# A streaming encoder layer on one core: forms of x1, low parts of the rows and slots of the down-projection begin at other bytes of a partition

## The chip, the cores and the metric

The kernel runs on one core of a Trainium2 chip. The metric is the device time of the whole program in microseconds; the median of three runs is compared.

## What is computed

One layer over 512 prompt rows and 32 rows of a continuing stream, 544 columns in all, in float32 with a model width of 2048:

```python
z = rmsnorm(x, g_attn) @ w_in                # 2048 -> 4608: queries, keys, values, memory queries, RNN
o_a, o_m, o_b = band attention, cross-attention into 256 memory tokens, causal conv + RG-LRU
x = x + concatenate([o_a, o_m, o_b]) @ w_out # 2048 -> 2048
up = rmsnorm(x, g_ffn) @ w_up                # 2048 -> 12288
up, f_conv_new = causal_dwconv(up, f_conv_past, conv_f_w, conv_f_b)   # width 3
val, gt = jnp.split(up, 2, axis=-1)
x = x + (jax.nn.gelu(gt) * val) @ w_down     # 6144 -> 2048
```

Besides `x`, keys, values and the last rows of each convolution are returned. `f_conv_new` (the last two rows of `up` of both groups) is what the kernel keeps in `f_last`.

## The kernel before, in words

**Numbers.** Each float32 operand of the large products is split into a high part of reduced precision (fp32r) and the fp32r rest, the low part. A product is then three matmuls: high weights by high rows, high weights by low rows, low weights by high rows. ACT writes the high parts, DVE the low ones.

**Layout.** Channels lie on the 128 partitions, the 544 rows along each partition. A matmul takes 128x128 weights and streams 272 columns (`HALF`), 1088 bytes of a partition.

**First stages (0 to 783 us).** `w_in` and `w_out` are multiplied in units of 96 matmuls: 16 tiles k, for each w_high by `xh` and `xl` for both halves, and w_low by `xh` for both halves (lines 2321, 2322 and 2324). `xh` and `xl` hold 16 tiles of 544 float32 each; the split weights stand in `wh` and `wl`. The out-projection is the last of it.

**Up-projection (783 to about 1800 us).** 48 cells g, one for two tiles of 128 of the 12288 outputs. Each cell is one step of a Strassen-like scheme with seven products p, each over 8 tiles k: 7 x 8 x 3 = 168 matmuls (lines 2688, 2689 and 2690 in `multiply`, which are w_high by high, w_high by low and w_low by high). The steady order on PE is 5, 6, 1 of the next cell, 7, 2 of the next cell, 4, 3. The moving operand of a product is a pair of forms (high, low) that stays in place for all 48 cells: `b_forms` at `overlay` for products 1, 2, 3, and `t1` to `t4` at `x_at` for 5, 6, 7, 4, over the bytes that `xh` and `xl` had. A form is 8 x 1088 = 8704 bytes, 34 times 256. The weights of a product stand in one of three slots of `ring_h` and `ring_l`, over `wh` and `wl`; a tile of weights is 512 bytes.

**Down-projection (about 1800 to 2309 us).** 32 cells of 7 x 6 x 3 = 126 matmuls on the same three lines. The forms of its operand are written to DRAM during the up-projection and read back into ten slots (`slot_at`), each with high part `fh` and behind it `fl`, 6528 bytes later, which is 25.5 times 256. The products use the slots in turn.

**Side work.** Per product, DVE and ACT make the combination of weights and split it (`ring_h` line 1403, `ring_l` line 1995); line 1467 copies 4 values of each up tile to `f_last`, which one DMA stores at cell 56 (line 892). SP issues the weight loads behind semaphores.

**Bytes.** The whole of SBUF is taken: `overlay + 6 * form` ends exactly at the top. From the sizes, with `rows` at byte 16512: `x_at` is 51328 and `wh_at` 137344, `wl_at` 153728, all 128 past a multiple of 256; `overlay` is 177120, 224 past one. So every `t` form, high and low, and `xh` and `xl` begin at 128 (modulo 256), like every tile of weights; every `b` form begins at 224. A step of k adds 64 (modulo 256). The slots of the down-projection have high 128 and low 0, but those at `overlay` 224 and 96.

Of the kernel before, what the change touches and what calls it, by code (L numbers as in the profile page):

```python
# [40 lines left out]
FT = D_FF // P  # L41
CB, CF = 4, 3
K8 = KT // 2
# [24 lines left out]
X1_UPPER = 4  # L68
T4_FIRST = 6
WARM = 11  # L70


PAR = {}
# [55 lines left out]
def encoder(nc, xT, memT, cache_kT, cache_v, cache_mkT, cache_mv, params, rel_table, w_in,  # L129
            w_mem_kv, w_rg_a, w_rg_i, w_out, w_up, w_down,  # L130
            yT, kT_out, vT_out, mkT_out, mvT_out, b_conv_out, b_h_out, f_conv_out):
    with ExitStack() as ctx:
        def sb(name, shape, dt=F32):
            return ctx.enter_context(nc.sbuf_tensor(name, shape, dt))
# [10 lines left out]
        def here():  # L145
            return -(-nc.sbuf_base // 32) * 32

        rows_at = here()
        rows = sb("rows", [P, KT, ROWS])
        x_at = here()  # L150
        xh = sb("xh", [P, KT, ROWS], F32R)
        xl = sb("xl", [P, KT, ROWS], F32R)
        raw_at = here()
        raw = sb("raw", [P, 2, 16 * P])
        wh_at = here()
# [5 lines left out]
        eps = sb("eps", [P, 1])  # L161
        zero = sb("zero", [P, 1])
        mean_rows = sb("mean_rows", [P, P])
        f_last = sb("f_last", [P, 2 * FT, 4])
        overlay = nc.sbuf_base

        def place(cursor, name, shape, dt=F32):

# [50 lines left out]
        def over(name, shape, offset, dt=F32):  # L219
            return nc.alloc_sbuf_tensor_at(name, shape, dt, offset=offset)  # L220
# [17 lines left out]
        assert 4 * 10 * P <= 4 * (2 * RT * P + ROWS + 2 * (CB - 1))  # L238

        form = K8 * HALF * 4  # L240
        assert overlay + 6 * form <= nc.sbuf_top, nc.sbuf_top - overlay


        b_forms = over("b_forms", [P, 3, 2, K8, HALF], overlay, F32R)
        bh, bl = b_forms[:, :, 0], b_forms[:, :, 1]
        s1_first = over("s1_first", [P, K8 * P], overlay + 5 * form)
        sum1 = over("sum1", [P, ROWS], overlay + 5 * form + 4 * K8 * P)
        sq1 = over("sq1", [P, ROWS], overlay + 5 * form + 4 * K8 * P + 4 * ROWS)
        t3h, t3l, t2h, t2l, t1h, t1l, t4h, t4l = (
            over(f"t{n}", [P, K8, HALF], x_at + n * form, F32R) for n in range(8))  # L250


        quarter = [over("pair0", [P, 4, K8 * P], raw_at), over("pair1", [P, 4, K8 * P], rows_at)]
# [8 lines left out]
        assert u_at + 24 * HALF + 4 * (3 * up_w + 2 * cv_w) <= rows_at + KT * ROWS * 4  # L262
# [16 lines left out]
        stage = [over("stage0", [P, 2, ROWS], rows_at + 16 * K6 * P),  # L279
                 over("stage1", [P, 2, ROWS], x_at + 5 * slot_size)]  # L280
        y_rest = over("y_rest", [P, 2, ROWS], u_at + slot_size)
        assert u_at + slot_size + 8 * ROWS <= rows_at + KT * ROWS * 4 and 5 * slot_size + 8 * ROWS <= 8 * form

        xc, ga, gi, dec, tan = (rows[:, n, :] for n in range(5))
        q_m = [rows[:, 5, :], rows[:, 7, :]]
# [286 lines left out]
        def _(sp):  # L572
# [266 lines left out]
            for g in range(CELLS - 1):  # L839
                first = PROD * ((g - FT + PAIRS_D) // PAIRS_D)  # L840
                left = -1 if g >= CELLS - PAIRS_D else (FT + PAIRS_D * CHUNKS - 1 - g) % PAIRS_D
                enters = left if g < FT else -1
                nears = left if g >= FT else -1
                if nears == 1 and g > FT + PAIRS_D:
                    load_form(first + 2)
                if g == FT + 5:
                    store_forms(FT - 1)
                refill(g, 0)
                if enters == 0 and g == FT - 1:
                    load_form(2)  # L850
                    load_form(3)
                    refill(g, 3)
                    load_form(4)
                    load_form(5)
                    refill(g, 2)
                    refill(g, 1)
                    load_form(6)
                elif nears == 0:
                    load_form(first + 5)
                    refill(g, 2)  # L860
                    load_form(first + 6)
                    refill(g, 3)
                    refill(g, 1)
                else:
                    refill(g, 2)
                    if g == FT - 2:
                        load_form(0)
                    refill(g, 3)
                    if nears == 1:
                        load_form(first + 3)  # L870
                    if g % 2 and 3 <= g < FT:
                        store_forms(g - 2)
                    if g == FT - 2:
                        load_form(1)
                    refill(g, 1)
                if g == FT + 1:
                    store_forms(FT - 3)
                elif g % 2 and g < FT - 1:
                    store_b11(g - 1)
                if nears == 1:  # L880
                    load_form(first + 4)
                if nears in (3, 4) and g > FT + PAIRS_D:
                    load_form(first + 4 - nears)
                if g in (FT + 2, FT + 3):
                    load_form(first + g - FT - 2)
                if g == FT + 2:
# [25 lines left out]
            sp.wait_ge(small_out, 16 * 3)  # L912
# [136 lines left out]
        def _(act):  # L1049
# [312 lines left out]
            def hi_x1(k):  # L1362

                f, n = form_of(k)
                act.wait_ge(tile_read, U_OUT + k + 1)
                if f:
                    nc.scalar.mul(bh[:, 2, n, :], rows[:, k, HALF:ROWS], col("g_ffn", k)).then_inc(b22_hi, 1)
# [4 lines left out]
                nc.scalar.mul(bh[:, f, n, :], rows[:, k, 0:HALF], col("g_ffn", k)).then_inc(x1_hi, 1)  # L1372

            def scale_x1(k):

# [79 lines left out]
            def tap_f(i, gate):  # L1455
# [6 lines left out]
                if i == 0 and gate:  # L1462
# [4 lines left out]
                nc.scalar.copy(f_last[:, tile, :].rearrange("p (c n) -> p c n", c=2), lasts  # L1467
                               ).then_inc(f_kept, 1)
                nc.scalar.activation(conv, buf[:, CF - 1:up_w], ACT.Identity,
                                     bias=col("conv_f_b", tile),  # L1470
# [28 lines left out]
            hi_op(5, 0)  # L1499
            n = K8 - 1  # L1500
            act.wait_ge(tile_read, U_OUT + last + 1)
            nc.scalar.mul(bh[:, 1, n, :], rows[:, last, 0:HALF], col("g_ffn", last)).then_inc(x1_hi, 1)
# [3 lines left out]
            nc.scalar.mul(bh[:, 2, n, :], rows[:, last, HALF:ROWS], col("g_ffn", last)).then_inc(b22_hi, 1)  # L1506
# [78 lines left out]
        def _(dve):  # L1585
# [392 lines left out]
            def lo_x1(k):  # L1978

                f, n = form_of(k)  # L1980
                dve.wait_ge(x1_hi, k + 1)
                v.scalar_tensor_tensor(bl[:, f, n, :], rows[:, k, 0:HALF], col("g_ffn", k),
                                       bh[:, f, n, :].bitcast(F32), ALU.mult, ALU.subtract
                                       ).then_inc(x1_lo, 1)

            def lo_t(n, dst, src, high):
# [142 lines left out]
            for m in range(KT - 3):  # L2129
# [10 lines left out]
                if m == K8 + 1:  # L2140
# [53 lines left out]
            v.tensor_tensor(bl[:, 2], rows[:, K8:KT, HALF:ROWS], bh[:, 2].bitcast(F32), ALU.subtract  # L2194
                            ).then_inc(b22_lo, 1)
            lo_op(3, 0)
            dve.wait_ge(t_lo, 7)
# [116 lines left out]
        def _(pe):  # L2314
# [340 lines left out]
            def multiply(p, i):  # L2655
# [20 lines left out]
                else:  # L2676
                    out = {2: y_bank, 5: q_bank, 3: q_bank}.get(p, x_bank)(i)
                if i < FT:
                    high, low = {1: (bh[:, 0], bl[:, 0]), 2: (bh[:, 1], bl[:, 1]), 3: (bh[:, 2], bl[:, 2]),
                                 5: (t1h, t1l), 6: (t2h, t2l), 7: (t3h, t3l), 4: (t4h, t4l)}[p]  # L2680
# [103 lines left out]
```

## Time and profile before

| what | value |
|---|---|
| median of 3 runs | 2312.46 us (2312.43 to 2312.79) |
| span of the profiled execution | 2310.7 us |
| PE busy | 2303.2 us, 18000 matmuls |
| weight loads (PEld) busy | 2284.7 us |
| DVE busy | 1780.9 us, 77% |
| ACT busy | 1156.9 us, 50% |
| TensorE clock granted | full in every slice |

The profiled span is 1.8 us under the median of the runs. A matmul's recorded length (289 ns) is longer than the distance from its start to the next one's start, since matmuls overlap in the array. The time of a stretch is therefore the number of matmuls times the distance of their starts, which is called the gap below.

### The profile page before, as it was taken

What the parts mean: (1) busy time and instruction counts of PE and PEld (TensorE: products, weight loads), DVE (VectorE), ACT (ScalarE), POOL (GpSimd) and SP (SyncE); (2) the same over time, 40 slices, a digit from 0 to 9 for tenths busy, and PEclk for the clock granted to TensorE, in tenths of its full rate; (3) what the DMA queues carried; (4) which work ended last, traced back from release to release, by engine and by line L of the source; (5) the groups of instructions that cost most, each with busy time, mean ns of one, the idle gap of its engine ahead of it and who ended that gap; (6) DMA issues with size and microseconds to landing.
All of it is one profiled execution on the core that took longest, in us unless ns stands there. A gap on an engine that the chain in (4) does not pass through costs nothing.

```text
span 2310.7 us, 44975 instructions
## 1 busy us (share of the span) xinstructions
PE 2303.2 (100%) x18000; PEld 2284.7 (99%) x18000; DVE 1780.9 (77%) x2410; ACT 1156.9 (50%) x1885; POOL 307.2 (13%) x258
## 2 busy tenths in 40 slices
PE   9999999999999999999999999999999999999999
PEld 8999999999999999999999999999999999999999
DVE  6788667665424888888888888888888988786876
ACT  4566454454322555555555455545555555454543
POOL 5100000000112111111121121111211110000000
PEclk9999999999999999999999999999999999999999
DMA  9522333332533434434343344343434678687864
GB/s 295 150 83 78 110 90 89 106 89 83 176 102 115 113 111 133 120 116 137 112 141 117 118 126 127 111 140 111 139 116 146 174 198 208 157 206 161 214 146 102
DMA packets 479142, 309.87 MB, mean 134 GB/s; under 512 B 10841, under 2 KB 457177, under 8 KB 478953
## 3 DMA queue, kind: packets, MB, share of 16 engines
q1 hardware_dynamic: 470520, 289.97, 42.6%
q0 software_dynamic: 8432, 17.27, 4.6%
q8 instruction: 132, 2.16, 0.4%
q14 instruction: 58, 0.47, 0.1%
HBM read 255.79 MB, written 53.51 MB: 134 GB/s over the span
## 4 chain that ended last, share of the span: by engine, by line
PE 63%; DVE 3%; issue 1%; ACT 0%; DMA 0%; DVEq 0%; ACTq 0%
PE out L2688 21%; PE out L2690 21%; PE out L2689 21%; DVE ring_l L1995 1%; DVE fl L2229 0%; DVE t L1988 0%; ACT ring_h L1403 0%; DVE pair L2022 0%; DVE s_buf L2005 0%; DVE out L2093 0%; DVE pair L2029 0%; DMA out_yT<-rows 0%; ACT t L1382 0%; DVE rows L2159 0%; DVE rows L2176 0%
## 5 line engine op out<-in xcount | busy, mean ns | idle before, releaser
L1995 DVE TENSOR_TENSOR ring_l<-pair,ring_h 128x1024 fp32r<-128x1024 f32 (+1 forms) x384 | 455.7, 1187 | 178.2 <-ACT ring_h L1403 178.1
L1403 ACT CAST ring_h<-pair 128x1024 fp32r<-128x1024 f32 (+1 forms) x384 | 383.0, 998 | 321.9 <-DVE pair L2022 228.0
L2688 PE MATMUL out<-t,ring_h 128*128 128x272 f32 x1536 | 443.8, 289 | 1.1 <-DVE ring_l L1995 0.6
L2690 PE MATMUL out<-t,ring_l 128*128 128x272 f32 x1536 | 444.1, 289 | 0.0
L2321 PE MATMUL out<-xh,wh 128*128 128x272 f32 x1600 | 442.7, 294 | 0.0
L2689 PE MATMUL out<-t,ring_h 128*128 128x272 f32 x1536 | 441.9, 288 | 0.0
L2322 PE MATMUL out<-xl,wh 128*128 128x272 f32 x1600 | 431.5, 288 | 0.0
L2688 PE MATMUL out<-fh,ring_h 128*128 128x272 f32 x1344 | 387.6, 288 | 2.3 <-DVE ring_l L1995 1.6
L2690 PE MATMUL out<-fh,ring_l 128*128 128x272 f32 x1344 | 387.5, 288 | 0.0
L2689 PE MATMUL out<-fl,ring_h 128*128 128x272 f32 x1344 | 386.3, 287 | 0.0
L2324 PE MATMUL out<-xh,wl 128*128 128x272 f32 x1600 | 331.8, 289 | 0.0
L2688 PE MATMUL out<-b_forms,ring_h 128*128 128x272 f32 x1152 | 331.7, 288 | 0.0
L2689 PE MATMUL out<-b_forms,ring_h 128*128 128x272 f32 x1152 | 330.6, 287 | 0.0
L2690 PE MATMUL out<-b_forms,ring_l 128*128 128x272 f32 x1152 | 330.0, 286 | 0.0
L2321 PEld LDWEIGHTS out<-xh,wh 128*128 128x128 f32 x1600 | 301.6, 188 | 2.1
L2322 PEld LDWEIGHTS out<-xl,wh 128*128 128x128 f32 x1600 | 301.0, 188 | 0.7
L2688 PEld LDWEIGHTS out<-t,ring_h 128*128 128x128 f32 x1536 | 289.2, 188 | 2.1 <-issue 1.7
L2689 PEld LDWEIGHTS out<-t,ring_h 128*128 128x128 f32 x1536 | 289.1, 188 | 0.0
L2690 PEld LDWEIGHTS out<-t,ring_l 128*128 128x128 f32 x1536 | 288.6, 188 | 0.0
L2688 PEld LDWEIGHTS out<-fh,ring_h 128*128 128x128 f32 x1344 | 253.4, 189 | 4.0 <-DVE fl L2229 2.0
L2689 PEld LDWEIGHTS out<-fl,ring_h 128*128 128x128 f32 x1344 | 252.9, 188 | 0.0
L2690 PEld LDWEIGHTS out<-fh,ring_l 128*128 128x128 f32 x1344 | 252.6, 188 | 0.0
(287 smaller groups left out, 3960.2 us busy)
## 6 DMA issues: line engine op xcount, KB each, us to landing
pair<-in_w_up SPq DMA_DIRECT2D x192, 512.0 KB, 3.9
raw<-in_w_in SPq DMA_DIRECT2D x36, 1024.0 KB, 5.5
pair<-in_w_down SPq DMA_DIRECT2D x64, 384.0 KB, 4.5
pair_d<-in_w_down SPq DMA_DIRECT2D x64, 384.0 KB, 4.5
h_forms<-fb SPq DMA_DIRECT2D x24, 816.0 KB, 6.0
fr<-h_forms SPq DMA_DIRECT2D x24, 816.0 KB, 6.7
out_yT<-stage POOLq DMA_DIRECT2D x31, 544.0 KB, 7.8
raw<-in_w_out SPq DMA_DIRECT2D x16, 1024.0 KB, 5.9
```

The source lines that it names most:

```text
L1403: nc.scalar.copy(ring_h[:, n % 3, 0:width(i)], weight_of(p, i)).then_inc(op_hi, 1)
L1995: v.tensor_tensor(ring_l[:, n % 3, 0:w], weight_of(p, i), ring_h[:, n % 3, 0:w].bitcast(F32), ALU.subtract).then_inc(op_lo, 1)
L2321: mm(dst, w_high, hs, start=first, stop=False)
L2322: mm(dst, w_high, ls, start=False, stop=False)
L2324: ins = mm(dst, w_low, hs, start=False, stop=last)
L2688: mm(out, w_high, high[:, k, :], start=opens and k == 0, stop=False, skip_group_check=True)
L2689: mm(out, w_high, low[:, k, :], start=False, stop=False, skip_group_check=True)
L2690: ins = mm(out, w_low, high[:, k, :], start=False, stop=k == tiles - 1, skip_group_check=True)
```

## The change

Nothing is added to or taken from the arithmetic. The bytes at which operands begin are changed:

- `x_at` is rounded up to a multiple of 256 (51456). `xl` begins 128 bytes later than before behind `xh`. The room of both grows to 70080 bytes, so that `raw`, `wh` and `wl` move up by 448 bytes: `wh_at` 137792, `wl_at` 154176, both 64 (modulo 256).
- `overlay` is rounded up to a multiple of 256 (176128). To find the room, `eps` and `zero` share one tile and `f_last` (1536 bytes) leaves its place: its first 52 tiles go behind `kept_c`, the other 44 behind `ub`. Two DMAs store it in place of one.
- The six `b` forms are moved by 0, 128, 160, 224, 272 and 400 bytes, the eight `t` forms (t3h, t3l, t2h, t2l, t1h, t1l, t4h, t4l) by 0, 64, 80, 80, 112, 112, 176 and 304.
- The slots of the down-projection are moved so that each begins at 0 or 128 (modulo 256).

```diff
+B_FIRST = (0, 128, 160, 224, 272, 400)
+T_FIRST = (0, 64, 80, 80, 112, 112, 176, 304)
+X_ROOM = 320
...
-        x_at = here()
-        xh = sb("xh", [P, KT, ROWS], F32R)
-        xl = sb("xl", [P, KT, ROWS], F32R)
+        x_at = -(-here() // 256) * 256
+        xh = nc.alloc_sbuf_tensor_at("xh", [P, KT, ROWS], F32R, offset=x_at)
+        xl = nc.alloc_sbuf_tensor_at("xl", [P, KT, ROWS], F32R, offset=x_at + 4 * KT * ROWS + 128)
+        sb("x_room", [P, (x_at - here() + 8 * KT * ROWS + X_ROOM) // 4])
...
-        overlay = nc.sbuf_base
+        overlay = -(-nc.sbuf_base // 256) * 256
...
+        def form_at(name, first):
+
+            lead = first % 32 // 4
+            t = over(name, [P, lead + K8 * HALF], first - 4 * lead, F32R)
+            return t[:, lead:].rearrange("p (k n) -> p k n", k=K8)
...
+        b_forms = [form_at(f"b{n}", overlay + n * form + B_FIRST[n]) for n in range(6)]
+        bh, bl = b_forms[0::2], b_forms[1::2]
...
         t3h, t3l, t2h, t2l, t1h, t1l, t4h, t4l = (
-            over(f"t{n}", [P, K8, HALF], x_at + n * form, F32R) for n in range(8))
+            form_at(f"t{n}", x_at + n * form + T_FIRST[n]) for n in range(8))
...
+        f_last = [over("f_last0", [P, F_SPLIT, 4], wl_at + 12 * K8 * P + 12 * HALF),
+                  over("f_last1", [P, 2 * FT - F_SPLIT, 4], u_at + 24 * HALF + 4 * (3 * up_w + 2 * cv_w))]
...
-        slot_at = [overlay, overlay + slot_size, x_at + 3 * slot_size, x_at + 2 * slot_size, x_at,
-                   x_at + slot_size, x_at + 4 * slot_size, overlay + 2 * slot_size,
-                   overlay + 3 * slot_size, u_at]
+        slot_at = [overlay, overlay + slot_size + 128, x_at + 3 * slot_size + 128, x_at + 2 * slot_size + 128,
+                   x_at, x_at + slot_size, x_at + 4 * slot_size + 256, overlay + 2 * slot_size + 256,
+                   overlay + 3 * slot_size + 256, u_at]
...
-                    sp.dma_start(f_conv_out, f_last[:]).then_inc(small_out, 16)
+                    sp.dma_start(f_conv_out[:, 0:F_SPLIT, :], f_last[0][:]).then_inc(small_out, 16)
+                    sp.dma_start(f_conv_out[:, F_SPLIT:, :], f_last[1][:]).then_inc(small_out, 16)
```

## Rows read from the trace of the kernel before

**Rows 1.** The page: busy time by engine, and the forty slices.

```profile
PE 2303.2 (100%) x18000; PEld 2284.7 (99%) x18000; DVE 1780.9 (77%) x2410; ACT 1156.9 (50%) x1885; POOL 307.2 (13%) x258
...
PEclk9999999999999999999999999999999999999999
```

**Rows 2.** Waits of PE, whole span: who waited for whom, us, times, longest.

```profile
PE out L2688 <- DVE ring_l L1995: 2.3, 6, 1.3
...
PE out L2688 <- DVE fl L2229: 0.3, 1, 0.3
```

**Rows 3.** Stretches: width, busy us and count (x) of PE, PEld, DVE, ACT, POOL.

```profile
834.64:1761.58 926.94, 926.94 (x7395) 926.94 (x7394) 799.40 (x1013) 480.74 (x793) 172.30 (x132) 1.00 0.41 124
1870.20:2296.58 426.38, 426.38 (x3405) 426.32 (x3403) 336.29 (x404) 216.91 (x318) 36.09 (x30) 1.00 0.72 175
1803.24:1870.20 66.96, 64.90 (x507) 63.49 (x505) 58.57 (x72) 35.44 (x55) 7.64 (x7) 1.00 0.63 166
...
575.40:780.00 204.60, 204.60 (x1626) 204.60 (x1625) 90.76 (x92) 66.02 (x76) 39.34 (x29) 1.00 0.42 126
```

**Rows 4.** PE groups by line and form: busy us and mean ns.

```profile
L2690 PE MATMUL out<-t,ring_l 128*128 128x272 f32 x1536 | 444.1, 289 | 0.0
...
L2690 PE MATMUL out<-fh,ring_l 128*128 128x272 f32 x1344 | 387.5, 288 | 0.0
...
L2324 PE MATMUL out<-xh,wl 128*128 128x272 f32 x1600 | 331.8, 289 | 0.0
...
L2690 PE MATMUL out<-b_forms,ring_l 128*128 128x272 f32 x1152 | 330.0, 286 | 0.0
```

**Rows 5.** Timeline of PE, cell 20: start us, length us; first matmul of each product.

```profile
1213.84 0.29 PE L2688 MATMUL out<-t,ring_h 128*128 128x272 f32 x1
...
1216.86 0.29 PE L2688 MATMUL out<-t,ring_h 128*128 128x272 f32 x1
...
1219.89 0.29 PE L2688 MATMUL out<-b_forms,ring_h 128*128 128x272 f32 x1
...
1222.88 0.29 PE L2688 MATMUL out<-t,ring_h 128*128 128x272 f32 x1
...
1225.90 0.29 PE L2688 MATMUL out<-b_forms,ring_h 128*128 128x272 f32 x1
...
1228.90 0.29 PE L2688 MATMUL out<-t,ring_h 128*128 128x272 f32 x1
...
1231.91 0.29 PE L2688 MATMUL out<-b_forms,ring_h 128*128 128x272 f32 x1
...
1234.91 0.29 PE L2688 MATMUL out<-t,ring_h 128*128 128x272 f32 x1
```

**Rows 6.** The same in the down-projection, products 4, 3 and the next 5.

```profile
2086.90 0.29 PE L2688 MATMUL out<-fh,ring_h 128*128 128x272 f32 x1
...
2089.14 0.29 PE L2688 MATMUL out<-fh,ring_h 128*128 128x272 f32 x1
...
2091.42 0.29 PE L2688 MATMUL out<-fh,ring_h 128*128 128x272 f32 x1
```

**Rows 7.** The same in the out-projection.

```profile
576.78 0.28 PE L2322 MATMUL out<-xl,wh 128*128 128x272 f32 x1
576.90 0.28 PE L2321 MATMUL out<-xh,wh 128*128 128x272 f32 x1
577.02 0.29 PE L2322 MATMUL out<-xl,wh 128*128 128x272 f32 x1
577.14 0.29 PE L2324 MATMUL out<-xh,wl 128*128 128x272 f32 x1
```

**Rows 8.** DVE groups by line and form: busy us and mean ns, then idle before.

```profile
L1995 DVE TENSOR_TENSOR ring_l<-pair,ring_h 128x1024 fp32r<-128x1024 f32 x288 | 362.8, 1260 | 128.7 <-ACT ring_h L1403 128.5
```

**Rows 9.** Instructions on the tile f_last.

```profile
L1467 ACT COPY f_last<-ub x96: 193/194/196, 820.5 to 1863.1; 128x4 f32<-128x4 f32 x96
L892 SPq DMA_DIRECT2D out_f_conv<-f_last x1: 542/542/542, 1945.6 to 1945.6; - x1
...
DMA to landing us min/median/max: 5.7/5.7/5.7
```

More of the change, by code:

```diff
@@ L70 @@
 WARM = 11
+F_SPLIT = 52
+B_FIRST = (0, 128, 160, 224, 272, 400)
+T_FIRST = (0, 64, 80, 80, 112, 112, 176, 304)
+X_ROOM = 320
 PAR = {}
@@ L160, in encoder @@
         rstd = sb("rstd", [P, 2, HALF])
-        eps = sb("eps", [P, 1])
-        zero = sb("zero", [P, 1])
+        eps_and_zero = sb("eps_and_zero", [P, 2])
+        eps, zero = eps_and_zero[:, 0:1], eps_and_zero[:, 1:2]
         mean_rows = sb("mean_rows", [P, P])
-        f_last = sb("f_last", [P, 2 * FT, 4])
-        overlay = nc.sbuf_base
+        overlay = -(-nc.sbuf_base // 256) * 256
         def place(cursor, name, shape, dt=F32):
@@ L240, in encoder @@
         form = K8 * HALF * 4
[L241 to L248, printed above, removed]
+        def form_at(name, first):
+            lead = first % 32 // 4
+            t = over(name, [P, lead + K8 * HALF], first - 4 * lead, F32R)
+            return t[:, lead:].rearrange("p (k n) -> p k n", k=K8)
+        assert overlay + 6 * form + B_FIRST[-1] <= nc.sbuf_top, nc.sbuf_top - overlay
+        b_forms = [form_at(f"b{n}", overlay + n * form + B_FIRST[n]) for n in range(6)]
+        bh, bl = b_forms[0::2], b_forms[1::2]
+        s1_first_at = overlay + 5 * form + -(-B_FIRST[-1] // 32) * 32
+        s1_first = over("s1_first", [P, K8 * P], s1_first_at)
+        sum1 = over("sum1", [P, ROWS], s1_first_at + 4 * K8 * P)
+        sq1 = over("sq1", [P, ROWS], s1_first_at + 4 * K8 * P + 4 * ROWS)
         t3h, t3l, t2h, t2l, t1h, t1l, t4h, t4l = (
-            over(f"t{n}", [P, K8, HALF], x_at + n * form, F32R) for n in range(8))
+            form_at(f"t{n}", x_at + n * form + T_FIRST[n]) for n in range(8))
+        assert T_FIRST[-1] <= X_ROOM
         quarter = [over("pair0", [P, 4, K8 * P], raw_at), over("pair1", [P, 4, K8 * P], rows_at)]
@@ L261, in encoder @@
         ub = over("ub", [P, 3 * up_w + 2 * cv_w], u_at + 24 * HALF)
-        assert u_at + 24 * HALF + 4 * (3 * up_w + 2 * cv_w) <= rows_at + KT * ROWS * 4
+        f_last = [over("f_last0", [P, F_SPLIT, 4], wl_at + 12 * K8 * P + 12 * HALF),
+                  over("f_last1", [P, 2 * FT - F_SPLIT, 4], u_at + 24 * HALF + 4 * (3 * up_w + 2 * cv_w))]
+        assert 12 * K8 * P + 12 * HALF + 16 * F_SPLIT <= 8 * 16 * P
+        assert u_at + 24 * HALF + 4 * (3 * up_w + 2 * cv_w) + 16 * (2 * FT - F_SPLIT) <= rows_at + KT * ROWS * 4
         val_at, gate_at = (0, up_w), 2 * up_w
@@ L279, in encoder @@
         stage = [over("stage0", [P, 2, ROWS], rows_at + 16 * K6 * P),
-                 over("stage1", [P, 2, ROWS], x_at + 5 * slot_size)]
+                 over("stage1", [P, 2, ROWS], x_at + 5 * slot_size + 256)]
         y_rest = over("y_rest", [P, 2, ROWS], u_at + slot_size)
-        assert u_at + slot_size + 8 * ROWS <= rows_at + KT * ROWS * 4 and 5 * slot_size + 8 * ROWS <= 8 * form
+        assert u_at + slot_size + 8 * ROWS <= rows_at + KT * ROWS * 4 and 5 * slot_size + 256 + 8 * ROWS <= 8 * form + X_ROOM
         xc, ga, gi, dec, tan = (rows[:, n, :] for n in range(5))
@@ L911, in _ @@
             sp.wait_ge(v_out, 16 * HA)
-            sp.wait_ge(small_out, 16 * 3)
+            sp.wait_ge(small_out, 16 * 4)
             sp.wait_ge(y_out[0], 16 * (CELLS - FT) // 2)
@@ L1366, in hi_x1 @@
                 if f:
-                    nc.scalar.mul(bh[:, 2, n, :], rows[:, k, HALF:ROWS], col("g_ffn", k)).then_inc(b22_hi, 1)
+                    nc.scalar.mul(bh[2][:, n, :], rows[:, k, HALF:ROWS], col("g_ffn", k)).then_inc(b22_hi, 1)
                 if k == 0:
@@ L1371, in hi_x1 @@
                     act.wait_ge(small_out, 16 * 2)
-                nc.scalar.mul(bh[:, f, n, :], rows[:, k, 0:HALF], col("g_ffn", k)).then_inc(x1_hi, 1)
+                nc.scalar.mul(bh[f][:, n, :], rows[:, k, 0:HALF], col("g_ffn", k)).then_inc(x1_hi, 1)
             def scale_x1(k):
@@ L1466, in tap_f @@
                 lasts = ub[:, n:n + 2 * (DEC + CF - 1)].rearrange("p (c n) -> p c n", c=2)[:, :, 0:CF - 1]
-                nc.scalar.copy(f_last[:, tile, :].rearrange("p (c n) -> p c n", c=2), lasts
+                nc.scalar.copy(f_last[tile >= F_SPLIT][:, tile % F_SPLIT, :].rearrange("p (c n) -> p c n", c=2), lasts
                                ).then_inc(f_kept, 1)
@@ L1501, in _ @@
             act.wait_ge(tile_read, U_OUT + last + 1)
-            nc.scalar.mul(bh[:, 1, n, :], rows[:, last, 0:HALF], col("g_ffn", last)).then_inc(x1_hi, 1)
+            nc.scalar.mul(bh[1][:, n, :], rows[:, last, 0:HALF], col("g_ffn", last)).then_inc(x1_hi, 1)
             act.wait_ge(tile_ready, U_END)
@@ L1505, in _ @@
             hi_t(t2h[:, 0:T4_FIRST, :], rows[:, 0:T4_FIRST, 0:HALF])
-            nc.scalar.mul(bh[:, 2, n, :], rows[:, last, HALF:ROWS], col("g_ffn", last)).then_inc(b22_hi, 1)
+            nc.scalar.mul(bh[2][:, n, :], rows[:, last, HALF:ROWS], col("g_ffn", last)).then_inc(b22_hi, 1)
             act.wait_ge(sums_x1, last)
@@ L1981, in lo_x1 @@
                 dve.wait_ge(x1_hi, k + 1)
-                v.scalar_tensor_tensor(bl[:, f, n, :], rows[:, k, 0:HALF], col("g_ffn", k),
-                                       bh[:, f, n, :].bitcast(F32), ALU.mult, ALU.subtract
+                v.scalar_tensor_tensor(bl[f][:, n, :], rows[:, k, 0:HALF], col("g_ffn", k),
+                                       bh[f][:, n, :].bitcast(F32), ALU.mult, ALU.subtract
                                        ).then_inc(x1_lo, 1)
@@ L2193, in _ @@
             dve.wait_ge(means_ready, N_X1ROWS + 1)
-            v.tensor_tensor(bl[:, 2], rows[:, K8:KT, HALF:ROWS], bh[:, 2].bitcast(F32), ALU.subtract
+            v.tensor_tensor(bl[2][:], rows[:, K8:KT, HALF:ROWS], bh[2][:].bitcast(F32), ALU.subtract
                             ).then_inc(b22_lo, 1)
@@ L2678, in multiply @@
                 if i < FT:
-                    high, low = {1: (bh[:, 0], bl[:, 0]), 2: (bh[:, 1], bl[:, 1]), 3: (bh[:, 2], bl[:, 2]),
+                    high, low = {1: (bh[0], bl[0]), 2: (bh[1], bl[1]), 3: (bh[2], bl[2]),
                                  5: (t1h, t1l), 6: (t2h, t2l), 7: (t3h, t3l), 4: (t4h, t4l)}[p]
```

## The prediction

> **What bounds the kernel now.** Read the page first: PE is busy 2303.2 of 2310.7 us and the clock is granted in full in all forty slices [rows 1]. Then PE's waits: over the whole span those on the weight splits come to 2.3 us, those on the forms of the down-projection to 0.3 us [rows 2]. So the end is set by PE's own stream, and nothing that another engine does faster can bring a measurable gain. What is left is the distance from one matmul's start to the next (the gap). The recorded length of 286 to 289 ns is the same for every form [rows 4] and says nothing of it, since matmuls overlap. The stretches do: a stretch counts the matmuls that touch it, about 2 more than start in it. In the up-projection 926.94 us hold 7395 - 2 = 7393 gaps of 125.4 ns; in the down-projection 426.38 us hold 3403 of 125.3 ns; in the out-projection 204.60 us hold 1624 of 126.0 ns [rows 3]. All of them stream 272 columns at the full clock; 272 / 2.4 GHz is 113.3 ns. So some 12 ns of each gap, close to a tenth of the kernel (about 17,000 x 12 ns = 204 us), is neither columns nor a wait on a semaphore.
>
> **Does that part depend on bytes?** This is what the change turns on, and the trace of before can be asked. In one cell the first matmuls of the products stand at 1213.84 (product 5), 1216.86 (6), 1219.89 (1), 1222.88 (7), 1225.90 (2), 1228.90 (4), 1231.91 (3) and 1234.91 [rows 5]. Products 5, 6, 7 and 4, whose forms begin at 128 (modulo 256), take 3.02, 3.03, 3.02 and 3.01 us for 24 matmuls, 125.8 ns each. Products 1, 2 and 3, whose forms begin at 224, take 2.99, 3.00 and 3.00 us, 124.9 ns each. The instructions have the same shape, weights from the same ring and the same three lines; only the forms differ, and with them their bytes. In the down-projection two products in a row of one cell, slots 9 and 0, take 2.24 us (high at 128, low at 0) and 2.28 us (224 and 96) for 18 matmuls: 124.4 and 126.7 ns [rows 6]. These are the levels between which the rows move a whole product: 124.4 at best, 126.7 at worst. They do not give a rule: 224 is the better start in one stage and the worse in the other, where low parts lie elsewhere. Single gaps lie wider: three in a row of 0.12 us stand in the out-projection [rows 7].
>
> Here a rule of the Trainium skill speaks against the change. SBUF — State Buffer, "Who interferes with whom", says that TensorE has two independent read ports, one for the moving operand and one for weight loads, and that it never waits on anyone. By that rule the byte at which an operand begins can cost nothing, and the sum would be 0. The difference of the products in rows 5 and 6 does not agree with it, unless the place in the cell makes it and not the byte.
>
> **The change part by part.**
> - *Forms of the up-projection (8064 matmuls, 48 x 168).* Weights go from 128 to 64 (modulo 256), and the pairs (high, low) from (128, 128) or (224, 224) to: product 1 (0, 128), 2 (160, 224), 3 (16, 144), 5 (112, 112), 6 (80, 80), 7 (0, 64), 4 (176, 48). None of these pairs stands in a row of before, and four products (3, 4, 5, 6) begin 16 past a multiple of 32, as no form of before does. The cost per matmul is bounded by the levels above: from 125.4 to 124.4 it is 1.0 x 8064 = 8.1 us gained, from 125.4 to 126.7 it is 10.5 us lost. I take the gain: before, the four products in which high part, low part and weights all begin on the same byte are slower than the three in which they don't [rows 5], and after it no high part begins where the weights do. Below 124.4 nothing is excluded; half way to 0.12 us [rows 7] is 122.2 ns, and would be 3.2 x 8064 = 25.8 us gained. I keep that as the far end.
> - *Slots of the down-projection (4032 matmuls).* High and low lie 128 apart in all, as in the faster product of rows 6, and the weights move by 64. 125.3 to 124.4 is 0.9 x 4032 = 3.6 us gained; the other bound, 126.7, 5.6 us lost. I take the gain, because it is the four slots at `overlay`, which hold the slow pair of rows 6, that lose their pair.
> - *Rows (xh, xl: 3 x 1600 matmuls, and 128 more at the end of the stage; 4928).* High and low were on the same byte as the weights and are 128 apart now. The gap is 126.0 ns [rows 3]. At 124.4 it is 7.9 us gained, at 126.7 3.4 us lost. In one unit the halves and tiles step over several starts already, so I take less than the whole, 1.0 ns, 4.9 us.
> - *Stretch between the stages.* From 1803.24 to 1870.20 us 505 gaps take 66.96 us, 132.6 ns each [rows 3]: about 3.6 us over the level, which is waiting on splits and forms. Faster matmuls don't shorten what DVE does there, so this stays. It is late next where PE gains.
> - *Cover by the other engines.* In the up-projection DVE is busy 799.40 of 926.94 us [rows 3], 2.9 us free in a cell of 21.07 us; a cell that is 168 x 1.0 ns = 0.17 us shorter, or even 0.54 us, doesn't use that up. The split of weights that PE would wait for takes 1.26 us per product against 3.0 us of PE [rows 8]. If that cover went, each split would delay PE by what it is late.
> - *f_last.* Same 96 copies of 194 ns on ACT, and one more DMA issue of 0.54 us on SP at 1945 us, landing in 5.7 us [rows 9]. Behind it on SP stand the weight loads of cell 58, which have more than a cell to land; PE never waits for a load there. Cost 0; if the cover were gone, 0.5 us. The merged `eps` and `zero`, and ACT and DVE reading forms at new bytes are costed at 0: they aren't on the path, and a form is read by them once in the up-projection.
>
> Sum: -8.1 - 3.6 - 4.9 = -16.6 us. Against the profiled execution 2310.7 - 16.6 = 2294.1 us; the runs lie 1.8 us above their profile, so 2295.9 us, rounded to 2296.
>
> **The rivals.**
> 1. *Bytes don't matter.* The products of rows 5 differ because of their place in the cell or of the bank that they write, and the average stays: 2312.5 us. For it speaks that 224 is fast in one stage and slow in the other, and that the rule quoted above has it so. Against it speaks that four products at different places of the cell and with different outputs take 3.02 us alike. The nearest form of it is that the new bytes are another mixture with the old average.
> 2. *High and low 128 apart is the wrong distance (the slower side).* Rows 6 show that distance twice: with the high part where the weights begin it gave 124.4 ns, with the high part 96 bytes behind them (slot 0) the worst level, 126.7. The change puts it everywhere: in products 1, 3 and 4, in all slots and between `xh` and `xl`, and now with the high part 64 or 192 behind the weights (208 and 112 in products 3 and 4), which no row shows. If all of these go to 126.7 and the rest stays, products 1 and 3 lose 1.8 x 2304 = 4.1 us, product 4 loses 0.9 x 1152 = 1.0, the slots 5.6 and the rows 3.4: 14.1 us, 2326.6 us. It decides as soon as the mean over these places lies over the old one by more than the other four products give back. For it: 96, the distance that was slow, is nearer to 64 and 112 than 0 is. Against it: the `b` forms of before also lie 96 behind the weights and are the faster ones [rows 5].
> 3. *More than the best level.* The pairs of the up-projection get to 122.2 ns, rows and slots to 124.4: 25.8 + 7.9 + 3.6 = 37.3 us, 2275 us. For it: single gaps of 0.12 us [rows 7]. Against it: no whole product of before comes near.
>
> **How the numbers follow.** Forecast (bytes matter and the new ones are better, 2284 to 2307): 0.50. Rival 3, under 2284: 0.16. Rival 1: 0.17. Rival 2 and its mixtures above 2317: 0.17. The predicted time is 2296 us. To hold 8 in 10, the range leaves out a tenth on either side: from 2275, the end of rival 3, to 2322, short of the whole price of rival 2 by a third. Both signs hold weight, but the faster cases hold most; their own range is 2275 to 2307. A measurement can tell 0.2% (4.6 us) from no change: faster 0.66, same 0.17, slower 0.17.
>
> **What would show each step.** Right: the up-projection from product 5 of cell 2 to that of cell 46 (926.94 us now) near 919.5 us, with products at 2.97 to 3.00 us; gaps of the out-projection near 125.0 ns and of the down-projection near 124.4; PE's waits under 5 us as now; DVE and ACT counts and means the same. Rival 1 shows the same sum of each cell, or products that keep their times with other bytes. Rival 2 shows products 1, 3 and 4, slots and rows at 126 ns or more and products 2, 5, 6 and 7 not. Wrong altogether would be waits of PE that grow, or an out-projection that moves while nothing else does.

## The result, and the profile after

| what | before | after |
|---|---|---|
| median | 2312.51 us (14 runs) | 2307.94 us (14 runs) |
| ratio, 95% interval | | 0.9981 (0.9973 to 0.9988) |
| span of the profiled execution | 2310.7 us | 2306.6 us |

The change makes the kernel 4.6 us (0.2%) faster. The forecast was a gain of 16.5 us. What bounds the kernel has not moved. The page of the changed kernel, busy time by engine and granted clock, stands against [rows 1]:

```profile
PE 2298.3 (100%) x18000; PEld 2280.0 (99%) x18000; DVE 1780.3 (77%) x2410; ACT 1157.2 (50%) x1885; POOL 307.5 (13%) x258
...
PEclk9999999999999999999999999999999999999999
```

The waits of PE over the whole span, against [rows 2]:

```profile
PE out L2706 <- DVE ring_l L2013: 2.4, 6, 1.3
...
PE out L2706 <- DVE fl L2247: 0.3, 1, 0.3
```

PE is 4.9 us less busy with the same 18000 matmuls, and its waits are what they were. So the difference lies in the gaps. The same four stretches as in [rows 3], each from the same matmul to the same matmul (the last is a stretch of equal length); line 2706 is now what line 2688 was:

```profile
831.86:1758.79 926.93, 926.93 (x7395) 926.93 (x7393) 798.73 (x1013) 480.92 (x793) 172.33 (x132) 1.00 0.41 124
1867.32:2292.50 425.18, 425.13 (x3405) 424.94 (x3403) 336.21 (x404) 217.25 (x318) 36.10 (x30) 1.00 0.71 176
1800.45:1867.32 66.87, 64.74 (x506) 63.41 (x505) 58.68 (x72) 35.16 (x55) 7.65 (x7) 1.00 0.64 166
575.00:779.60 204.60, 204.60 (x1635) 204.60 (x1634) 92.32 (x93) 67.63 (x76) 40.04 (x29) 1.00 0.42 125
```

Take width by count less 2, as before. In the out-projection more matmuls fit into 204.60 us: 1633 in place of 1624, a gap of 125.3 ns after 126.0. The steady down-projection takes 425.18 us after 426.38. The stretch between the stages takes 66.87 after 66.96. The up-projection takes 926.93 us where it took 926.94, and this is the large stage, with 44 cells in the stretch. Along the trace, the up-projection's stretch begins 2.8 us earlier (831.86 after 834.64), gives nothing, the stage change gives 0.1 us and the down-projection 1.2 us: together the 4.1 us of the span.

An unchanged sum doesn't mean that nothing happened in there. These are the first matmuls of the products 5, 6, 1, 7, 2, 4, 3 and the next 5 in cell 20, against [rows 5]:

```profile
1211.06 0.29 PE L2706 MATMUL out<-t,ring_h 128*128 128x272 f32 x1
...
1214.06 0.29 PE L2706 MATMUL out<-t,ring_h 128*128 128x272 f32 x1
...
1217.06 0.29 PE L2706 MATMUL out<-b,ring_h 128*128 128x272 f32 x1
...
1220.08 0.29 PE L2706 MATMUL out<-t,ring_h 128*128 128x272 f32 x1
...
1223.08 0.29 PE L2706 MATMUL out<-b,ring_h 128*128 128x272 f32 x1
...
1226.08 0.29 PE L2706 MATMUL out<-t,ring_h 128*128 128x272 f32 x1
...
1229.10 0.29 PE L2706 MATMUL out<-b,ring_h 128*128 128x272 f32 x1
...
1232.12 0.29 PE L2706 MATMUL out<-t,ring_h 128*128 128x272 f32 x1
```

Before, products 5, 6, 7 and 4 took 3.01 to 3.03 us and 1, 2, 3 took 2.99 to 3.00. Now 5, 6, 7 and 2 take 3.00 us, and 1, 4 and 3 take 3.02. Products 5, 6 and 7 got faster, 1 and 3 got slower, 2 and 4 kept their times to 0.01 us, and the sum is the same to 10 ns in 21 us. In the down-projection the two products of [rows 6] have changed places:

```profile
2083.55 0.29 PE L2706 MATMUL out<-fh,ring_h 128*128 128x272 f32 x1
...
2085.81 0.29 PE L2706 MATMUL out<-fh,ring_h 128*128 128x272 f32 x1
...
2088.05 0.29 PE L2706 MATMUL out<-fh,ring_h 128*128 128x272 f32 x1
```

Product 4 (slot 9, high part still at 128 and low at 0, but weights at 64) takes 2.26 us for 18 matmuls where it took 2.24, 125.6 ns. Product 3 (slot 0, now high 0 and low 128) takes 2.24 where it took 2.28, 124.4 ns. Slot 9 kept its own bytes; only the weights' bytes moved. The other five products of this cell went from 2.25 or 2.26 us to 2.24.

The side work, against [rows 9]:

```profile
L1485 ACT COPY f_last<-ub x96: 193/194/198, 817.7 to 1860.3; 128x4 f32<-128x4 f32 x96
L909 SPq DMA_DIRECT2D out_f_conv<-f_last x1: 542/542/542, 1942.8 to 1942.8; - x1
L910 SPq DMA_DIRECT2D out_f_conv<-f_last x1: 431/431/431, 1943.4 to 1943.4; - x1
```

The copies are unchanged, the second DMA adds 0.43 us on SP's queue, and nothing on PE follows from it.

### The profile page after: what moved, and what is told of

It reads as the page before. It is cut to its first block, busy times and chain, and to the rows that moved or that the text cites. A ratio compares the mean times of both kernels' runs of the same rounds, so it can differ in the third digit from the quotient of the medians.

```text
span 2306.6 us, 44976 instructions
## 1 busy us (share of the span) xinstructions
PE 2298.3 (100%) x18000; PEld 2280.0 (99%) x18000; DVE 1780.3 (77%) x2410; ACT 1157.2 (50%) x1885; POOL 307.5 (13%) x258
## 4 chain that ended last, share of the span: by engine, by line
PE 95%; DVE 3%; issue 1%; ACT 0%; DMA 0%; SPq 0%; DVEq 0%; ACTq 0%
PE out L2706 21%; PE out L2707 21%; PE out L2708 21%; PE out L2339 9%; PE out L2342 9%; PE out L2340 9%; PE out L2350 2%; PE out L2452 1%; DVE ring_l L2013 1%; DVE fl L2247 0%; PE out L2545 0%; PE out L2434 0%; ACT ring_h L1421 0%; DMA pair<-in_w_up 0%; DVE t L2006 0%
## 5 line engine op out<-in xcount | busy, mean ns | idle before, releaser
L2706 PE MATMUL out<-b,ring_h 128*128 128x272 f32 x1152 | 332.2, 288 | 0.0
L2707 PE MATMUL out<-b,ring_h 128*128 128x272 f32 x1152 | 332.2, 288 | 0.0
L2708 PE MATMUL out<-b,ring_l 128*128 128x272 f32 x1152 | 331.2, 287 | 0.0
```

What stands on the lines that cost most here:

```text
L2706: mm(out, w_high, high[:, k, :], start=opens and k == 0, stop=False, skip_group_check=True)
L2707: mm(out, w_high, low[:, k, :], start=False, stop=False, skip_group_check=True)
L2708: ins = mm(out, w_low, high[:, k, :], start=False, stop=k == tiles - 1, skip_group_check=True)
```

## The experiments

The question had two parts. Does a byte set the gap at all, or does something else hold the cell of the up-projection at 21.067 us? And if it does, which property of the byte? Every kernel below is the changed one with other starts, unless said otherwise. The stretch shown of the up-projection runs each time from the first matmul of product 5 in cell 2 to that of cell 46, 7392 gaps, so its width alone is to be read.

### e1, all the old bytes in the new code

```diff
+B_FIRST = (0,) * 6
+T_FIRST = (0,) * 8
+X_ROOM = 256
# and, in words:
+x_at, wh_at at 128 (modulo 256), overlay at 224, xl directly behind xh, the old slot_at
```

> The changed kernel (f_last in two gaps, merged eps and zero, forms cut one by one), but every operand of the large products begins at the same byte modulo 256 as in the kernel before. If the bytes alone make the difference: the kernel before's gaps in every stage (126.0 to 126.1 ns in the out-projection, 21.067 us per cell of the up-projection, 125.33 ns in the steady down-projection) and its time, a ratio of 1.000 within 0.001. If the moved rows of the convolution or their second DMA have a part in it, the down-projection or the end differs by up to 1 us.

Measured: 2312.69 us, a ratio of 1.000 (0.9991 to 1.0009). The stretches of up-projection, down-projection and out-projection:

```profile
834.43:1761.36 926.93, 926.93 (x7394) 926.93 (x7393) 799.54 (x1013) 480.95 (x793) 172.49 (x132) 1.00 0.41 124
1869.96:2296.57 426.61, 426.50 (x3404) 426.31 (x3403) 336.48 (x404) 217.25 (x318) 36.11 (x30) 1.00 0.71 175
575.40:780.00 204.60, 204.60 (x1626) 204.60 (x1625) 90.95 (x92) 65.80 (x75) 39.51 (x29) 1.00 0.42 125
```

Up- and out-projection are the kernel before, within 0.01 us and one gap: 926.93 us, and 1626 matmuls in 204.60 us. The down-projection takes 426.61 us after 426.38, and the whole is the same within 0.1%. So the moved `f_last`, its second DMA and the merged tile cost and bring nothing that shows; what the change does, it does by bytes. The weights of e1 lie 256 bytes further up than those of the kernel before (wh at 137600 after 137344), equal only modulo 256, and the gaps are the same.

### e2 and e3, one start for all forms

e2 is e1 with the t forms at 224 like the b forms:

```diff
-T_FIRST = (0,) * 8
+T_FIRST = (96,) * 8
```

> As e1, but the eight t forms begin at 224 (modulo 256) like the b forms, and xl 256 bytes later (no change modulo 256). Theory A (the byte makes the gap of a product): all seven products run at the 124.9 ns of the b products, a cell of the up-projection takes 168 x 124.86 ns = 20.98 us in place of 21.067, 4.2 us less over 48 cells. Theory B (something else holds the cell at 21.067 us, in both kernels alike, and bytes only move time between products): the cell stays at 21.067 us.

```profile
834.95:1761.00 926.05, 926.05 (x7394) 926.05 (x7393) 799.51 (x1013) 481.07 (x793) 172.85 (x132) 1.00 0.41 124
```

e3 has all forms of the changed kernel at byte 0, weights at 64:

```diff
-B_FIRST = (0, 128, 160, 224, 272, 400)
-T_FIRST = (0, 64, 80, 80, 112, 112, 176, 304)
+B_FIRST = (0, 0, 0, 0, 0, 0)
+T_FIRST = (0, 0, 0, 0, 0, 0, 256, 256)
```

> The changed kernel with all fourteen forms of the up-projection at byte 0 (modulo 256); weights stay at 64, rows and slots as changed. Theory A: the cell differs from 21.067 us, by up to 1% either way (bounds 124.4 and 126.7 ns: 20.90 to 21.29 us), and the other stages are those of the changed kernel. Theory B: 21.067 us again.

```profile
832.66:1764.88 932.22, 932.22 (x7395) 932.22 (x7394) 799.08 (x1013) 481.12 (x793) 172.34 (x132) 1.00 0.41 123
```

The whole is 2312.43 us in e2 and 2314.49 us in e3, one run each. The cell moves: 926.05 / 44 = 21.047 us in e2 (125.28 ns), 932.22 / 44 = 21.187 us in e3 (126.11 ns). Theory B falls. That before and after both have 21.067 us is then two mixtures with the same mean, a coincidence as far as these runs show. Theory A doesn't stand as written either. e2 should have had the 124.9 ns of the b products in all seven, and has 125.28. In e2 the b products have the very bytes that they had before, and only the t products between them have moved. So a product's gap in a mixture depends on its neighbours: in [rows 5] each b product stands behind a t product. Product 6 is the only one there behind a product that begins on its own byte (modulo 256), and its 3.03 us are e3's level (21.187 / 7 = 3.027 us).

### e6, the weights moved and not the forms

```diff
-X_ROOM = 320
+X_ROOM = 352
 (forms as in e3; moves wh and wl, and with them both rings, from 64 to 96)
```

> As e3 (all forms of the up-projection at byte 0), but the weights of every stage moved from 64 to 96 (modulo 256). Forms keep their bytes. If only the distance between form and weights counts: the distance is now 32 past a multiple of 64 as in e2, and each product takes the 125.28 ns of e2, a cell 21.047 us. If the byte of the form itself counts: 126.11 ns as in e3, 21.187 us.

```profile
831.50:1757.55 926.05, 926.05 (x7394) 926.05 (x7393) 798.94 (x1013) 481.34 (x793) 172.32 (x132) 1.00 0.41 124
1866.21:2297.00 430.79, 430.79 (x3404) 430.78 (x3403) 336.59 (x404) 217.29 (x318) 36.09 (x30) 1.00 0.71 173
575.00:779.60 204.60, 204.60 (x1638) 204.60 (x1637) 92.77 (x93) 67.97 (x76) 39.97 (x29) 1.00 0.41 125
```

926.05 us, the very number of e2, with the forms on the bytes of e3. So the weights' byte counts as well as the form's. e2 had forms at 224 and weights at 128, e6 has forms at 0 and weights at 96: other absolute bytes, and distances (byte of the form less byte of the weights) that are equal up to the steps of 64 that the tiles k make anyway. Product 6 before, at 128 over weights at 128, and e3, at 0 over weights at 64, agree in the same way. This speaks for the distance as what sets the gap, but does not prove it: few levels occur, and below e5 and e7, and e8 and e9, share one to 0.01 us with distances that differ. The whole takes 2314.18 us in one run, since the other stages follow the weights too, both ways: the down-projection rises to 430.79 us (126.6 ns; the changed kernel has 425.18), the out-projection falls to 204.60 / 1636 = 125.1 ns.

### e7 and e8, steps of 16 bytes

```diff
-B_FIRST = (0, 0, 0, 0, 0, 0)
-T_FIRST = (0, 0, 0, 0, 0, 0, 256, 256)
+B_FIRST = (16, 16, 16, 16, 16, 16)
+T_FIRST = (16, 16, 16, 16, 16, 16, 272, 272)   # e8: 48 and 304
```

> As e3, but all forms of the up-projection at byte 16 (modulo 256), weights at 64. If starts that are 16 past a multiple of 32 are worse than the others, the gap is over 126.11 ns; if they are another distance like the rest, it lies anywhere between 124.4 and 126.1 ns; if 16 bytes make no difference, it is 126.11 ns as in e3.

> As e3 and e7, with all forms of the up-projection at byte 48 (modulo 256), weights at 64: a distance of 16 short of a multiple of 64, where e3 is at 0 (126.11 ns), e7 at 16 past (125.00) and e2 at 32 (125.28). If the gap falls with being off a multiple of 64, it is below 125.3 ns again, a cell near 21.0 us. If the sign of the distance counts, it may lie up to 126.7 ns.

The up-projection and, of e7, the down-projection:

```profile
831.61:1755.61 924.00, 924.00 (x7395) 924.00 (x7393) 799.17 (x1013) 480.89 (x793) 172.34 (x132) 1.00 0.41 124
1864.14:2289.18 425.04, 425.04 (x3404) 424.94 (x3403) 336.30 (x404) 217.00 (x318) 36.10 (x30) 1.00 0.72 176
```

```profile
832.47:1760.58 928.11, 928.11 (x7395) 928.11 (x7393) 799.13 (x1013) 480.50 (x793) 172.15 (x132) 1.00 0.41 124
```

924.00 us (125.00 ns) at 16, 928.11 us (125.56 ns) at 48. With e3 and e6 this is a whole turn: 126.11 ns at a distance that is a multiple of 64, 125.00 at 16 past one, 125.28 at 32, 125.56 at 48. Sixteen bytes matter, 16 past and 16 short are not the same, and starts off a multiple of 32 are not the bad ones. e7 alone, with one start for all forms, is 2305.45 us in its single run, e8 is 2311.37 us in its own.

### e5 and e9, high and low part 128 apart everywhere

```diff
+high parts of all forms and slots at 0, low parts at 128 (modulo 256), by their order in memory:
+B_FIRST = (0, 128, 128, 256, 256, 384)
+T_FIRST = (0, 128, 128, 256, 256, 384, 384, 512)   # e9: each 16 more, weights 64 in both
-X_ROOM = 320
+X_ROOM = 576   # e9: 832; xl, wh and wl move up by 256 bytes, in e9 by 512
```

> The changed kernel, but every pair of forms and every slot has its high part at 0 and its low part at 128 (modulo 256), weights at 64: the distance at which the slots at `overlay` and `x_at` of the changed kernel show 124.44 to 124.5 ns. If the distances of high and low part from the weights alone set a product's gap, whatever the stage and the place: cell of the up-projection 168 x 124.5 = 20.92 us (7 us less over 48 cells than the changed kernel's 21.067), steady down-projection 15.69 us per cell, total about 2299 us. If the neighbours in the order of products or the stage decide, the cell stays within 21.0 to 21.2 us and the total within 2305 to 2313 us.

> As e5 (high and low parts 128 apart everywhere), with the forms of the up-projection 16 bytes later: high 16, low 144, weights 64. Expected from e5 and e7, which both give 125.00 ns by different means: if the two add, the gap is about 124.0 to 124.6 ns and a cell 20.83 to 20.93 us; if 125.0 is a floor of the stream, it stays at 125.0 and the cell at 21.00 us.

Measured: e5 2304.83 us, 0.9969 (0.9957 to 0.9981); e9 2312.18 us in one run. The up-projection and the down-projection of each, and a later part of the latter (from 1935 us in e5, from 2130 us in e9):

```profile
831.19:1755.19 924.00, 924.00 (x7394) 924.00 (x7393) 799.01 (x1013) 480.55 (x793) 171.97 (x132) 1.00 0.41 124
1863.64:2289.31 425.67, 425.15 (x3404) 424.77 (x3403) 336.27 (x404) 217.19 (x318) 36.11 (x30) 1.00 0.71 175
1935.00:2289.00 354.00, 354.00 (x2839) 354.00 (x2838) 274.01 (x332) 175.75 (x261) 26.46 (x22) 1.00 0.69 169
```

```profile
832.62:1760.72 928.10, 928.10 (x7394) 928.10 (x7393) 799.27 (x1013) 481.08 (x793) 172.46 (x132) 1.00 0.41 124
1869.18:2295.12 425.94, 424.08 (x3405) 423.52 (x3403) 336.29 (x404) 217.19 (x318) 36.10 (x30) 1.00 0.71 176
2130.00:2289.00 159.00, 159.00 (x1280) 159.00 (x1279) 123.69 (x149) 80.38 (x119) 12.03 (x10) 1.00 0.71 170
```

e5's up-projection has 125.00 ns, not the 124.5 that slot 0 shows in the down-projection of the changed kernel; e9 has 125.56. So a level seen in one stage doesn't carry over to another (8 tiles k in place of 6, among other things), and the two good moves, 16 bytes and 128 apart, don't add: at 128 apart the 16 bytes cost 0.56 ns where at 0 apart they brought 1.11. In e9 the weights also lie 256 bytes further up than in e5; between the kernel before and e1 that changed nothing.

### e10, rows and slots 16 bytes later as well

```diff
+xh, xl, fh, fl and fr begin 16 bytes later; the forms as in e7
```

> As e7, but rows (xh 16, xl 144) and slots (16 and 144, or 144 and 16) are also 16 bytes later, so that every moving operand of the large products lies 16 off a multiple of 64 from the weights. If the distance acts alike in every stage: the out-projection and the down-projection keep or better their 125.27 and 124.96 ns, in all 0 to 5 us less than e7. If not, one of these stages is slower and the total lies over e7's 2305.5 us.

Measured: 2311.74 us, 0.9996 (0.9987 to 1.0005).

```profile
834.47:1758.47 924.00, 924.00 (x7395) 924.00 (x7393) 799.48 (x1013) 480.95 (x793) 172.11 (x132) 1.00 0.41 124
1867.16:2294.78 427.62, 427.62 (x3405) 427.54 (x3403) 336.53 (x404) 217.17 (x318) 36.09 (x30) 1.00 0.72 175
575.00:779.60 204.60, 204.60 (x1627) 204.60 (x1627) 90.57 (x91) 65.95 (x75) 38.90 (x29) 1.00 0.42 126
```

The up-projection keeps its 924.00 us. The out-projection goes to 204.60 / 1625 = 125.9 ns and the down-projection to 427.62 us, 2.6 us more than e7. What is best for one stage is bad for the next.

### e11, the low parts of the rows back on the byte of the high ones

```diff
-        xl = ...(offset=x_at + 4 * KT * ROWS + 128)
+        xl = ...(offset=x_at + 4 * KT * ROWS + 256)
```

> The changed kernel with one part undone: xl begins 256 instead of 128 bytes later, so that xh and xl are on the same byte modulo 256 again, weights at 64. If distance alone counts, the in- and out-projection are back at the gaps of before (125.76 and 126.09 ns; their distance was a multiple of 64 and is one again), the up-projection begins 2.9 to 3.3 us later, at 783.5 to 784.2 us, and the other stages are those of the changed kernel. If the move of the weights made the gain of these stages, they stay at 125.07 and 125.27 ns.

Measured: 2309.36 us in one run.

```profile
832.79:1759.73 926.94, 926.94 (x7395) 926.94 (x7393) 798.79 (x1013) 480.98 (x793) 172.38 (x132) 1.00 0.41 124
575.00:779.60 204.60, 204.60 (x1635) 204.60 (x1634) 92.10 (x92) 66.98 (x76) 40.07 (x29) 1.00 0.42 125
```

The out-projection holds 1635 matmuls in 204.60 us, as in the changed kernel. The expectation of the old gaps fails: the 128 bytes between `xh` and `xl` are not what made the 0.7 ns there. The up-projection's stretch begins 0.9 us later than in the changed kernel, which is within the spread of kernels with equal bytes ahead of it. What is left of the change to the out-projection is the distance of `xh` from the weights, 0 before and 64 short now. That all multiples of 64 are alike holds for a form, whose tiles pass through all four; the rows step by 128 per tile and by 64 per half, in another order. That this order is the reason was not tried.

### e4, fewer columns

```diff
+                    n_c = HALF if k == 0 else 256
-                    mm(out, w_high, high[:, k, :], ...)
+                    mm(out[:, 0:n_c], w_high, high[:, k, 0:n_c], ...)   # and so the other two
```

> The changed kernel, but in up- and down-projection every matmul of the tiles k >= 1 streams 256 of its 272 columns (16 columns of each product get only the first tile's share; weight loads and the number of instructions stay). If the gap is set by streaming the columns, it falls by 16 / 2.4 GHz = 6.7 ns to about 118.5 ns, and a cell to about 20.1 us. If it is set by the issue of instructions or by the weight loads, it stays at 125 ns and the cell near 21.07 us.

This kernel leaves out 16 of the 272 columns in all tiles but the first of each product, in up- and down-projection, and takes 2258.49 us in one run. The up-projection, and five first matmuls (products 5, 6, 1, 7, 2 of a cell):

```profile
831.01:1723.25 892.24, 890.65 (x7394) 882.75 (x7393) 799.69 (x1013) 478.17 (x792) 193.39 (x132) 1.00 0.43 129
```

```profile
1196.36 0.29 PE L2707 MATMUL out<-t,ring_h 128*128 128x272 f32 x1
...
1199.38 0.36 PE L2707 MATMUL out<-t,ring_h 128*128 128x272 f32 x1
...
1202.33 0.30 PE L2707 MATMUL out<-b,ring_h 128*128 128x272 f32 x1
...
1205.19 0.29 PE L2707 MATMUL out<-t,ring_h 128*128 128x272 f32 x1
...
1208.03 0.29 PE L2707 MATMUL out<-b,ring_h 128*128 128x272 f32 x1
```

The idle time of the weight loads in the up-projection's stretch, and what happens ahead of product 6 of this cell:

```profile
PEld out L2707 <- issue: 9.5, 44, 0.8
```

```profile
1198.01 1.22 DVE L2013 TENSOR_TENSOR ring_l<-pair,ring_h 128x1024 fp32r<-128x1024 f32 x1 [1.17 <-ACT ring_h L1421]
...
1199.35 0.19 PEld L2707 LDWEIGHTS out<-t,ring_h 128*128 128x128 f32 x1 [0.18 <-issue]
```

Products 1 and 7 take 2.86 and 2.84 us; three of their 24 matmuls have 272 columns, so the others take (2.86 - 3 x 0.125) / 21 = 118.3 ns. The gap follows the columns: it is the stream that PE waits for, not the issue of instructions. 256 / 2.4 GHz is 106.7 ns, so the excess is still 12 ns. The cell falls by less: 892.24 / 44 = 20.28 us, where 21 x 125.4 and 147 x 118.3 ns make 20.02. Products 5 and 6 take 3.02 and 2.95 us. Once per cell, 44 times in the stretch, the weight loads stand idle, 9.5 us in all. In the cell shown this is ahead of product 6: the split of its weights ends at 1199.23 us, the load follows at 1199.35, and DVE had itself waited 1.17 us for ACT's high part. So a gain of 1 us per cell is more than the other engines cover.

### e12, the best parts together

```diff
+B_FIRST, T_FIRST as in e7
+slot_at: all at 0 (modulo 256), u_at + 128
```

> The best parts together: the forms of e7 (all at 16, weights 64: 125.00 ns), rows as changed (125.27 ns in the out-projection), and all ten slots high 0, low 128. The cell of the up-projection is 21.00 us. In the down-projection the same bytes gave 15.727 us per cell in e5 and 15.680 us in e9, so the cell is one of these two: 0.4 to 1.9 us less than e7 over the steady 27 cells, 2303.5 to 2305 us in all. If a wait at cells 52 to 63 grows with it, as in e9 (2.3 us there), it is e7's time again.

Measured: 2305.12 us, 0.9966 (0.9954 to 0.9978).

```profile
831.51:1755.51 924.00, 924.00 (x7395) 924.00 (x7393) 799.28 (x1013) 480.94 (x793) 171.99 (x132) 1.00 0.41 124
1864.04:2288.87 424.83, 423.77 (x3404) 423.46 (x3403) 336.19 (x404) 217.04 (x318) 36.09 (x30) 1.00 0.71 176
1935.00:2289.00 354.00, 354.00 (x2847) 354.00 (x2846) 274.40 (x333) 176.84 (x262) 26.46 (x22) 1.00 0.69 169
```

PE's waits from 1867 us to 2290 us in e12; the changed kernel has none in that stretch:

```profile
PE out L2706 <- DVE ring_l L2013: 1.1, 1, 1.1
```

From 1935 us on the gap is 354.00 / 2845 = 124.4 ns, and in e5, with the same bytes modulo 256 in this stage, 354.00 / 2837 = 124.8 ns. e9 has e12's gap: 159.00 / 1278 = 124.4 ns. The bytes are not equal throughout. The weights of e5 lie 256 bytes further up than those of e12, those of e9 lie 512 further up, so modulo 512 e9 is like e12 and e5 is not. That 256 bytes of the weights make the difference isn't shown either, since the kernel before and e1 differ by as much and have the same gaps. Nor is it the up-projection that ran before: e5 and e12 have the same 924.00 us there and e9 has 928.10. The cause of the two levels stays open. The lower gap is worth 1.1 us over that part; one wait of 1.1 us on a weight split at the change of chunks gives it back, and the stretch of the down-projection is 424.83 us after 425.04 in e7.

## Why the prediction was right or wrong, point by point

**What bounds the kernel: right.** Waits of PE stayed at 2.4 us on splits, and in every kernel but e4 most of the difference lies in the gap between matmuls (e8, e9 and e12 have 1 to 2 us of waits in the down-projection besides). e4 shows that the gap is a matter of streaming.

**Bytes matter: right**, and e6 and e2 show it without the place in the cell: same products, same order, other bytes. The two independent read ports of SBUF — State Buffer in the Trainium skill, section "Who interferes with whom", would have all of e2, e3, e6, e7 and e8 at the same time. The traces do not agree with the rule for these fp32r operands: the stretches lie from 924.00 to 932.22 us, and e6 shows that the weights' byte is part of it.

**Forms, 8.1 us: wrong, 0.0 measured.** This is the step that failed. It priced the forms at 124.4 ns, a level from a slot of the down-projection, and took support from the 124.9 ns that the b products had in a mixture. Neither was to be had in the up-projection: e2 puts all products on the b products' byte and gets 125.28 ns, and in no kernel that streams all columns did the cell go below 125.00 ns (e5, e7, e10, e12), 2.9 us under 926.93 for 44 cells; even the best of them would have given 3.2 of the 8.1 us. The reason given for the sign, that starting on the weights' byte is slow, holds in one way: a distance that is a multiple of 64 is the slowest of the four (e3). But the tiles step by 64 bytes, so products 1 and 7, at 0 over weights at 64, still lie at a multiple of 64, which the prediction took for being off the weights' byte. The other pairs lie at distances of many kinds, and products 1 and 3 lost what 5, 6 and 7 gained. What each pair does alone doesn't give the mixture either: product 1 has the pair of e5 (0 and 128), and takes 3.02 us here and 3.00 there.

**Slots, 3.6 us: a third of it, 1.2 us measured.** The step overlooked that slots which keep their bytes change their distance when the weights move. In the cell of [rows 6] slot 0 won (2.28 to 2.24 us) and slot 9 lost (2.24 to 2.26). The level itself was within reach: with slot 9 moved too, e12 holds 124.4 ns over whole cells.

**Rows, 4.9 us: the right sign, mis-sized.** All stages ahead of the up-projection's stretch give 2.8 us, of which the out-projection's 1633 gaps of 0.7 ns are 1.1. The seven kernels with the same bytes, modulo 256, in these stages (the changed one, e3, e5, e7, e8, e9, e12) begin that stretch between 831.19 and 832.66 us, so the 2.8 us are known to about 1 us. The credit for it to the 128 bytes between high and low part fails in e11, for the out-projection.

**Stage change, cover, f_last: right at 0** (0.1 us, no new wait, and e1). In e4, which gains 0.8 us per cell, the cover of the up-projection ends. In the down-projection single waits of 0.4 to 1.4 us on a split appear in e5, e8, e9 and e12. e8 has the changed kernel's bytes there and a slower up-projection, so these waits are not shown to come from faster matmuls.

**The rivals.** Rival 1 in its weaker form, another mixture with the old average, is what the up-projection did, though for another reason than that bytes don't matter. The order of rival 2's mark, products 1, 3 and 4 slower than 2, 5, 6 and 7, is in the trace (3.02 against 3.00 us), but they stay under 126 ns, and 128 apart is not the cause as such: e5 has it everywhere and is at the fastest level, and the slots and rows did not rise to 126 ns. Rival 3 fell: no cell came near 122 ns.

**The time.** 2307.9 us lies in the range of 2275 to 2322 us, but just outside that of the faster cases, 2275 to 2307, and the forecast gain was 3.6 times the measured one.

**Open:** why the excess over 272 / 2.4 GHz is 12 ns at all, what in the two streams collides, whether the distance alone sets the gap, and why bytes that are equal modulo 256 run at two levels (e5 against e9 and e12). The runs show what moves the gap, not what lies behind it.

## What to carry to other kernels

When the bounding engine is busy throughout and its matmuls are still a tenth slower than their columns, look at the gap by product, and at the bytes of both operands together and not each by itself. Equal bytes modulo 256 may not be enough (e5 and e12). Don't price such a change by the best product seen in a mixture: make one start for all, run it, and compare whole cells (four starts 16 bytes apart spread the up-projection by 0.9% here, and a single one, e7, beat fourteen chosen ones by 2.5 us, in one run). And when moving one operand, remember that all distances to it move, in every stage that shares it.

## What the runs showed of the hardware that was not expected

- The gap of fp32r matmuls of 272 columns at the full clock depends on the bytes of both operands: 126.11, 125.00, 125.28 and 125.56 ns with the moving operand 0, 16, 32 and 48 bytes past a multiple of 64 from the weights, with high and low part on one byte (e3, e7, e6, e8). At 32 the weights moved (e6) and the forms moved (e2) give the same 926.05 us.
- Gaps are exact: the kernel before and e1, and the changed kernel and e11, agree to 0.01 us in 927 us.
- TensorE: Matmul & The Clock Gate in the Trainium skill, section "Back-to-back issue gap", gives N / 2.4 + 2.5 ns as the gap of an isolated matmul at the full clock, an estimate of 115.8 ns for 272 columns, and says that in a stream of weight loads and matmuls both set the spacing. The stream here has 125.0 ns at best in the up-projection and 124.4 in the down-projection.
- The same bytes modulo 256 in the down-projection ran at 124.8 ns in e5 and 124.4 ns in e12, each steadily for over 350 us. Their weights differ by 256 bytes; e9, whose weights differ from e12's by 512, runs at 124.4. The cause is open.
